# Two row groups for the samples' state update, the heads' norm gain folded into w_out, and attention's first rows between additions, in a hybrid decoder layer on 8 cores

**Profile.** The page is one execution under the profiler, slowest core; times in us unless marked ns, Lnnn a source line. Parts: engine busy times, 40 slices in busy tenths (PEclk is TensorE's granted clock), DMA queues, the critical chain, the costliest instruction groups (busy, mean ns, idle before and its releaser), DMA issues.

```text
span 982.1 us, 17016 instructions; the slowest of 8 cores (975.5 to 982.1 us)
## 1 busy us (share of the span) xinstructions
PE 906.5 (92%) x5911; PEld 530.8 (54%) x5911; DVE 429.2 (44%) x980; ACT 455.2 (46%) x805; POOL 174.8 (18%) x231
## 2 busy tenths in 40 slices
PE   2778998989896999999999999999999999999995
PEld 1557786767574543333334556555566556555563
DVE  2245565575766259575684222222221222223345
ACT  3254555535463556666557333333335334335542
POOL 2274535545654000000010000000000000000000
PEclk9888999998797999999999999999999999999998
DMA  8996451402115576566769502350052300001112
GB/s 189 191 175 114 126 108 24 151 1 66 55 35 88 90 161 181 132 153 169 194 126 160 102 1 36 52 86 1 1 86 39 48 1 1 1 1 76 76 77 119
DMA packets 27891, 85.75 MB, mean 87 GB/s; under 512 B 4224, under 2 KB 12704, under 8 KB 22816
## 3 DMA queue, kind: packets, MB, share of 16 engines
q0 software_dynamic: 9280, 42.03, 26.8%
q1 hardware_dynamic: 18528, 42.63, 13.0%
HBM read 113.34 MB, written 13.34 MB: 129 GB/s over the span
## 4 chain that ended last, share of the span: by engine, by line
PE 84%; DVE 5%; DMA 4%; ACT 3%; issue 3%; POOL 1%; DVEq 0%; ACTq 0%; POOLq 0%; SPq 0%
PE ps L362 78%; DMA xT<-xp 2%; DMA wv<-wi_v 2%; PE ps L583 2%; ACT sq L867 1%; PE ps L703 1%; DVE hT L1285 1%; POOL rst L1668 1%; ACT ez L867 1%; PE ps L830 1%; ACT rst L867 1%; DVE hm L1285 1%; DVE S L1285 1%; PE ps L723 0%; ACT L867 0%
## 5 line engine op out<-in xcount | busy, mean ns | idle before, releaser
L362 PE MATMUL ps<-a,wdn 128*128 128x452 bf16 (+1 forms) x1280 | 227.6, 337 | 0.0
L362 PE MATMUL ps<-hfT,wup 128*128 128x452 bf16 (+1 forms) x1280 | 227.4, 338 | 0.1
L1608 DVE TENSOR_TENSOR xT<-ps,xT 128x452 f32<-128x452 f32 (+1 forms) x160 | 93.9, 587 | 297.2 <-PE ps L362 297.1
L362 PEld LDWEIGHTS ps<-a,wdn 128*128 128x128 bf16 x1280 | 124.1, 97 | 100.3
L362 PEld LDWEIGHTS ps<-hfT,wup 128*128 128x128 bf16 x1280 | 124.9, 98 | 98.7 <-issue 0.6
L867 ACT ACTIVATE rr<-ps 128x452 f32<-128x452 f32 (+1 forms) x160 | 82.2, 514 | 204.2 <-PE ps L362 203.9
L867 ACT ACTIVATE a<-rr 128x452 bf16<-128x452 f32 (+1 forms) x160 | 87.8, 549 | 15.0 <-ACT rr L867 0.4
L362 PE MATMUL ps<-hm,A 128*128 128x512 bf16 x256 | 60.4, 391 | 7.7 <-DVE hm L1285 7.7
L362 PE MATMUL ps<-ex,B 128*128 128x512 bf16 x256 | 60.8, 380 | 0.6 <-DVE ex L1497 0.6
L1285 DVE SCALAR_TENSOR_TENSOR junk<-Kt,qb 128x256 bf16<-128x256 f32 x128 | 45.5, 420 | 11.2 <-DMA Kt<-ck 6.2
L867 ACT ACTIVATE sq<-xT 128x1024 bf16<-128x1024 f32 (+1 forms) x38 | 45.1, 1224 | 4.5 <-DMA xT<-xp 4.4
(11 more groups left out here) (212 smaller groups left out, 1157.2 us busy)
## 6 DMA issues: line engine op xcount, KB each, us to landing
Kt<-ck SPq DMA_DIRECT2D x16, 1024.0 KB, 6.9
xT<-xp SPq DMA_DIRECT2D x8, 1024.0 KB, 8.3
Vb<-cv POOLq DMA_DIRECT2D x16, 512.0 KB, 8.2
wup<-w_up POOLq DMA_DIRECT2D x8, 1024.0 KB, 13.2
wdn<-w_down POOLq DMA_DIRECT2D x8, 1024.0 KB, 17.1
y_p<-yH SPq DMA_DIRECT2D x8, 904.0 KB, 3.8
wout<-w_out POOLq DMA_DIRECT2D x1, 2048.0 KB, 19.9
xT<-w_km POOLq DMA_DIRECT2D x1, 2048.0 KB, 19.9
```

The lines of the kernel that those rows point to most:

```text
L362: i = e.matmul(out, lhsT=lhs[k], rhs=rhs[k], start=k == 0, stop=k == len(lhs) - 1)
L1608: e.tensor_tensor(out=xv, in0=ps[:, 0:n_], in1=xv, op=ALU.add).then_inc(*S.inc("ps_out_dve", ("dn", p_, b, ct)))
```

**Old kernel.**

| what | us |
| --- | --- |
| median of 3 runs (985.06 to 987.54) | 987.38 |
| the profiled execution | 983.59 |
| its span on the slowest core (7); the others span 975.5 to 981.8 | 982.1 |
| TensorE busy, core 7 | 906.5 (92%) |
| VectorE, ScalarE, GpSimd busy | 429.2, 455.2, 174.8 |

**Task.**

```python
h = _rmsnorm(x, norm_mix_g)
u, q, k, v, gate, f_low = jnp.split(jnp.einsum('btd,dc->btc', h, w_in), SPLITS, axis=-1)
pool_out = _pool_mixer(u_ext, ...)                 # trailing windows 2/4/8/16
log_f = jax.nn.log_sigmoid(f_low @ w_forget_up + b_forget) / GLA_GATE_NORM
# gated linear attention, 4 heads, dk = 64, dv = 128; for a sample (one token):
state = jnp.exp(last_c[:, :, 0, :])[..., None] * state + jnp.einsum('bhjd,bhjv->bhdv', k_c, v_c)
o = _rmsnorm(o, gla_norm_g).reshape(b, t, GLA_WIDTH).astype(x.dtype) * jax.nn.silu(gate)
mixed = jnp.concatenate([pool_out, o], axis=-1)
x = x + jnp.einsum('btc,cd->btd', mixed, w_out)
hm = _rmsnorm(x, norm_mem_g)                       # cross-attention into 256 memory tokens
x = x + softmax(hm w_qm k^T / 16) v w_om
hf = _rmsnorm(x, norm_ffn_g)
x = x + jnp.square(jax.nn.relu(hf w_up)) @ w_down
```

**Change tried.**

1. **State update.** Keys and values of the samples now stand twice, in rows 0 to 15 (first head of each pair) and rows 32 to 47 (second head), 48 rows in all with zeros between; the identity `id48` selects both rows of a sample. A product of 48 rows by 128 columns then gives both heads' update in their own halves of the partitions. A piece needs one PSUM tile instead of two and four VectorE instructions on 128 partitions instead of eight on 64. For this `hTs` is 48 columns wide (copied, with zeros between), moved to another place, and `ks` and `vs` are zeroed at the start and filled by two copies each.
2. **Gain.** `gain_gates` (8 instructions of 128 x 1024 on GpSimd, one a block) is gone. `gain_out` multiplies the lower half of `wout` by the gain once, in four instructions on GpSimd, queued after `gates(0)` and ahead of `pooled_rows(1, (2, 3))`; `wo` waits for it. The samples' `s_mix` loses the gain too.
3. **Attention's first rows.** Rows 0 to 3 of `hm` come ahead of block 6's additions, rows 4, 5 and 6 between these, row 7 after the last, ahead of block 7's masks.

```diff
@@ pe_program
             def wo(b, j):
                 ps = take(("wo", b, j))
                 p.wait_ge(*S.at("pooled", (b, 3)))
+                p.wait_ge(*S.at("wout_gain", 0))
...
             def s_outer(i):
                 p.wait_ge(*S.at("kM", i))
                 p.wait_ge(*S.at("ps_out_act", "sv"))
+                ps = take(("sU", i))
                 for ss in range(2):
-                    key = ("sU", 2 * i + ss)
-                    ps = take(key)
                     for a in range(2):
-                        m = e.matmul(ps[:, a * 256:(a + 1) * 256], lhsT=kM[i % 2][:, ss, a * 128:(a + 1) * 128], rhs=vs[:, a * 256:(a + 1) * 256], start=True, stop=True)
-                    m.then_inc(*S.inc("ps_full", key))
+                        m = e.matmul(ps[:, (2 * ss + a) * 128:(2 * ss + a + 1) * 128], lhsT=kM[i % 2][:, ss, a * 128:(a + 1) * 128], rhs=vs[:, a, :], start=True, stop=True)
+                m.then_inc(*S.inc("ps_full", ("sU", i)))
@@ dve_program
+                ps = take(("sU", i))
                 for ss in range(2):
                     s = 2 * i + ss
-                    ps = take(("sU", s))
                     for a in range(2):
-                        for r in range(2):
-                            P = slice(r * 64, (r + 1) * 64)
-                            m = stt(S0[i % 2][P, ss, a, :], S0[i % 2][P, ss, a, :], dec[P, a, s:s + 1], ps[P, a * 256 + r * 128:a * 256 + (r + 1) * 128], ALU.mult, ALU.add)
-                    m.then_inc(*S.inc("ps_out_dve", ("sU", s)))
+                        m = stt(S0[i % 2][:, ss, a, :], S0[i % 2][:, ss, a, :], dec[:, a, s:s + 1], ps[:, (2 * ss + a) * 128:(2 * ss + a + 1) * 128], ALU.mult, ALU.add)
+                m.then_inc(*S.inc("ps_out_dve", ("sU", i)))
...
+                if b == NBLK - 2:
+                    hmid(0, range(4))
                 if b >= 0:
                     for j in range(3):
                         add_x(b, j)
-                if b == NBLK - 2:
-                    hmid(0, range(4))
+                        if b == NBLK - 2:
+                            hmid(0, range(4 + j, 5 + j))
...
-                    scale_rows("sn", 0, xT[:, :, T:TT], hTs, rstds[:], "hT", "s")
+                    v.wait_ge(*S.at("ps_full", ("fold", 3, 1)))
+                    e.memset(hTs[:, :, 16:32], 0.0)
+                    scale_rows("sn", 0, xT[:, :, T:TT], hTs[:, :, 0:16], rstds[:], "hTs", 0)
+                    v.wait_ge(*S.at("hTs", 0))
+                    e.tensor_copy(out=hTs[:, :, 32:48], in_=hTs[:, :, 0:16]).then_inc(*S.inc("hT", "s"))
...
             b = NBLK - 1
+            hmid(0, range(7, 8))
             masked(b, 0)
             masked(b, 1)
-            hmid(0, range(4, 8))
@@ pool_program
             def gates(b):
                 g_.wait_ge(*S.at("rst2", (b, 1)))
-                g_.wait_ge(*S.at("sg", b))
+                g_.wait_ge(*S.at("ps_out_act", ("g", b, 1)))
                 e.tensor_tensor(out=rst2[:], in0=rst2[:], in1=sg[:], op=ALU.mult).then_inc(*S.inc("rg", b))
 
-            def gain_gates(b):
+            def gain_out():
+
                 g_.wait_ge(*S.at("consts", "w_poolT"))
-                g_.wait_ge(*S.at("ps_out_act", ("g", b, 1)))
-                e.tensor_tensor(out=sg[:], in0=sg[:], in1=glag[:].unsqueeze(2).broadcast_to([128, 4, BLK]), op=ALU.mult).then_inc(*S.inc("sg", b))
+                g_.wait_ge(*S.at("w_out", 0))
+                for hh in range(4):
+                    i = e.tensor_scalar(out=wout[:, 4 + hh, :], in0=wout[:, 4 + hh, :], scalar1=glag[:, hh:hh + 1], scalar2=None, op0=ALU.mult)
+                i.then_inc(*S.inc("wout_gain", 0))
...
-                gain_gates(b)
                 if ni:
                     s_keys(i0)
                     s_keys(i0 + 1)
...
                 gates(b)
+                if b == 0:
+                    gain_out()
                 pooled_rows(nx, (2, 3))
...
-            gain_gates(NBLK - 1)
             gates(NBLK - 1)
```

54 lines of the change are left out of this document (33 added, 21 removed).

**Outcome.** Change in run time: -1.7%.

The changed kernel takes 970.89 us (median; range 969.20 to 971.38) where the kernel before, run beside it, takes 987.46: a ratio of 0.9834 with a 95% interval of 0.9806 to 0.9863. In some executions one half of the chip runs slower: they count in the medians, which they raise by up to 0.6 us, and are left out of all ranges, ratios and means. The profiled execution took 971.38 us; its slowest core is core 4 with 969.5, core 7 spans 962.2 and core 0 965.9.

A forecast was written before the change was run, and what follows sets the result against it. TensorE bounds the kernel, busy 906.5 of 982.1 us, so idle stretches and their clock decide. Core 0: 0.9 - 4.8 - 0.5 - 9.4 = -13.8, to 966.6; slowest span 15.5 lower: 987.4 - 15.5 = 971.9 us, range 967 to 979.5.

The forecast's parts named there:

- Attention's rows: Attention's start: 6.6 us earlier plus 2.4 us of clock, 9.0 us on core 7; 9.4 us on core 0.
- block 6: State update in block 6: no such stall there, as no `hT` is made, so nothing gained.
- the gain's profit: Removing `gain_gates` from a waiting GpSimd: brings nothing, except at block 7, where it is counted with attention's rows.
- the gain's price: `gain_out` ahead of the first `wo`: four instructions of 2.65 us, ended at 85.0, so `wo` waits 0.9 us.
- State update, block 4: Block 4: denser updates let `wo` start 4.8 us earlier, on core 7 and core 0.
- State update, block 5: Block 5: denser updates let `wo` start 5.15 us earlier on core 7; 0.5 us given to core 0.
- Rival C: Blocks 4 and 5: clock falls all the same, `g` holds `wo`, 2.5 us less gained per block, 974.4; chance 0.13.
- Both hold if the clock stays up: Condition on the gains of 4.8 us in block 4 and 5.15 us in block 5: TensorE keeps full clock.
- rival A: First `wo`: slow `gain_out` makes it wait 3.8 us plus 2.3 of clock, 6.1 instead of 0.9, 977.1; chance 0.16.
- rival B: Attention's start: GpSimd makes seven `hm` rows 2.8 us longer; gain 4.1 instead of 9.0 us, 976.8; chance 0.14.
- The slowest core: Whole span: core 0 slowest afterwards at 966.6 us, core 7 at 964.1; slowest span falls from 982.1 by 15.5 us.
- A slip: `gain_out` at the skill's GpSimd rate: four instructions in 6.1 us, the sum 0.9 us better, given as 971.1.

The follow-up runs named there:

- state_only: The kernel before with only the denser state update: 976.45 us.
- old_state: The changed kernel with its whole state part undone (one row group, two PSUM tiles and 16 half-width updates for two pieces): 976.3 us.
- u_gain: The changed kernel with `gain_gates` back at the head of each block and `gain_out` taken out: 969.03 us.
- after_again: The changed kernel run once more, nothing altered, as the measure for the runs beside it: 970.34 us.
- rows_only: The kernel before with only the order of attention's first rows changed, gates still scaled on GpSimd: 977.95 us.

**Why the prediction came out as it did.**

**The time**: 971.9 forecast, 970.9 measured. Attention's rows were sized well. The state update was sized from core 7 alone, too high for the others in both blocks; block 6 and the gain's profit, which overlap and were both put at nothing, made up for a part of that, and the gain's price was too low. So the mechanisms held in the main, and that the sum comes out within 1 us is in part luck.

- *Attention's rows*: 6.6 us of start plus 2.4 of clock. Measured 6.7 between g7 and H, and 3.61 instead of 5.98 us for the first 16 products, which is the 2.4. Undone alone it costs 8.0, done alone it gives 10.6 us, around the 9.0. Two details of the way there missed. VectorE, not `wo`, sets the start: its rows between additions take 0.74 and the first four 0.91 us each, so it never waits for an addition. And on core 4 1.1 us of the clock's gain is given back at the last output projection. The idle left before H is 1.03 us (forecast 1.1).
- *State update, block 4*: `wo` 4.8 us earlier, on core 0 as on core 7. Measured on core 7 230.73 - 225.67 = 5.1 us, but 2.3 on core 0 and 2.7 in the mean over the cores. Core 7 alone had its gate projection at the low clock before (5.21 us, the others 3.67), and that is what the others didn't have to give. The instruction was mis-sized, 0.363 us forecast and 0.27 measured (2.15 us for 8), and so was the wait before `s_read` (2.1 forecast, 1.71); the bank's 0.8 us and the lateness of `mixO` (0.9 forecast, 0.78 measured) were right.
- *State update, block 5*: 5.15 us on core 7, 0.5 on core 0. Measured up to `wo(5)` 4.7 and 1.7 us, 2.9 in the mean. Core 7's 37.2 us from `wo(4)` to `wo(5)` before was the exception: the others had 33.4 to 34.9.
- *Block 6*: nothing forecast, 1.7 us measured. The state update alone gives 0.3 (`state_only`), the rest of the change without it 0.7 (`old_state`); the scaling of the gates, put back, takes 1.3 away again (`u_gain`).
- *Rival C* (the clock falls all the same) came true on most cores: in block 4 on seven of eight (gate projection 4.95 to 6.41 us), in block 5 on core 7 only (5.32). "Both hold if the clock stays up" thus failed in block 4, but the price is under the 2.5 us that I gave it: from the projection's start to `wo(4)` the seven take 5.3 us in the mean and core 7 takes 4.6, as 0.8 us of it are a wait for `mixO` there, so 0.7 us. On the seven the clock is at 0.50 in the projection's first us and rises within it.
- *The gain's price*: an instruction at 2.65 us, a wait of 0.9. Measured 2.91 us each, within the bounds, so the 4 x 0.26 = 1.04 us go on the wait, and 0.25 us more pass from GpSimd's end at 84.44 to `wo` at 84.69: 0.9 + 1.04 + 0.25 = 2.2, measured 1.9 to 2.8 us, and 2.8 us in the mean of g1-g2, where some cores have the low clock behind the wait. A third of the way to rival A. The middle of two bounds was poorer than the upper one, which was the same operation.
- *The gain's profit*: the step that failed. The prediction said of `gain_gates` that "its other seven copies bring nothing", as GpSimd waited anyway and TensorE waited for nothing behind them. The runs show 0.5 us in g2-g3, whose way is open, and 0.8 and 1.3 in blocks 5 and 6: there mostly not through TensorE waiting for GpSimd, but through VectorE's instructions beside it, which the pushed `kM` stretches, and the chain scan, `sq`, norm behind them. I had weighed that contention at `hm` (rival B) and nowhere else. By luck these 2.6 us more than pay for the 1.9 us by which the price at the first output projection was undersized.
- *Rival B*: the rows are stretched, by 0.9 us for four, a third of its 2.8 us, and hardly on the path.
- *The slowest core*: 966.6 forecast from core 0, measured 969.5 on core 4, which had started late; on cores 0 and 7 the forecast of 966.6 and 964.1 met 965.9 and 962.2, and in the second run 965.0 and 966.6. On core 0 that is luck: 2.1 of its 14.5 us are an earlier start, 2.0 are block 6, and block 4 gave 2.3 for 4.8. The slowest span fell by 12.6 us and not by 15.5. That the median nevertheless lies 1 us under the forecast is the 3.8 us between the profiled execution and the median of before, which the changed kernel doesn't have (971.38 and 970.89): luck as well. The mean span, which blurs less, fell by 15.3 us between the kernel before and `after_again`.
- *A slip*: with a `gain_out` that costs nothing the forecast's sum is 971.9 - 0.9 = 971.0, not 971.1. The measured 2.91 us an instruction lies between the two rows that were taken as bounds.

**What to carry to other kernels.**

An instruction that is moved off an idle engine is not free in profit or in price: look at what it lies beside, not only at who waits for it; here 1.9 us on a waiting GpSimd pushed the next instruction onto a scan that fed the longest chain, and the eight of them cost about as much as the direct wait that replaced them. When a stall on one engine is halved, ask what stands between it and the next late thing on the other engines: one cast and the read of it, standing ahead of the next link, held back 4.6 us, nearly a third of what the whole change had won. And with eight cores that start 5 to 7 us apart, price an edit on all of them, by the intervals between fixed places in the program; one core's low-clock stretch is no rule. Choose the places with care, too: a place that itself moves against the low clock shows gains in one interval and hides them in the next.

**What the runs showed of the hardware.**

- VectorE's updates of 128 partitions by 128 elements stand 0.26 to 0.27 us apart in a row (2.15 us for 8, while one is recorded at 0.34 us), those of 64 partitions in turn on the lower and the upper half 0.36 us apart (5.77 us for 16, one at 0.35 us). So the wide form overlaps with its successor and the split form doesn't, and an instruction on twice the partitions took less time in a row, not equal time. The Trainium skill (Perfetto Trace Analysis, "Optimizing Scalar/DVE Operations") says that part of an instruction's profiled latency overlaps with the next instruction; the wide form agrees (0.27 us apart at a length of 0.34), the split form doesn't.
- GpSimd's `TENSOR_SCALAR` on bf16, 128 x 1024, takes 2.91 us, for 1024 elements 1.5 times what a two-input product of as many fp32 elements took the earlier trace rows.
- The same wait of 2.4 us is followed by a low clock in the changed kernel and not in `rows_only`. So a wait's length alone does not say here what the clock does.
